# Loads of the mixture's first weights issued in the mixer's tail, and the context's work moved to other rounds of the mixture

## The diff under test

The mixer's memory is laid out anew, so that three more tiles at its upper end are dead once the last attention heads have been multiplied. The loads of the shared gate and of six tiles of rounds 0 and 1 (gate 0, up 0, gate 1) are issued there, between the first and the second tile of w_out; both down tiles of round 1 are issued before the ids are waited for. The ring of the rounds behind keeps its size, 10 slots in the first layer and 11 in the second. The context's rows, and in the second layer the tensors that were kept, are loaded after the ids. The context's jobs go to other rounds (for the projections now 5, 10, 13, 15, 17, 19; before 2, 6, 7, 10, 15, 17), the second layer's heads as well, and the shared expert's down product stands one round later. The core of the diff:

```diff
-            if i >= NRING + NAPART and weights.fresh is not None:
-                ended(sp, weights.fresh, "pe", "act", "dve")
-                weights.fresh = None
...
+        def load_apart(sp, i, key, used, src):
+
+            turn, weights.turn, size, weights.size = weights.turn, i, weights.size, len(tiles)
+            load(sp, key, used, src)
+            weights.turn, weights.size = turn, size
...
-                (self.hT, self.PQ, self.PQt, self.Z, self.GS, self.qT, self.kT, self.oaT, self.obT, self.yT,
-                 self.PP, self.PT, self.gain, self.tabs, self.sg, self.sbv, self.lg, self.lb, self.ws, self.TM) = carve(
-                    0, 2048, 1536, 1280, 2048, 4096, 1024, 512, 1024, 1024, 2048, 8 * 256, 2 * 512, 640, 256,
-                    512, 512, 1024, 1024, 1024, 1536)
+                (self.yT, self.PQt, self.sg, self.tabs, self.lg, self.lb, self.PQ, self.TM, self.sbv, self.GS, self.Z, self.kT,
+                 self.oaT, self.obT, self.gain, self.ws) = carve(
+                    0, 2048, 1280, 512, 256, 1024, 1024, 1536, 1536, 512, 4096, 2048, 512, 1024, 1024, 640, 1024,
+                    end=ARENA - NEXTRA * 2048)
+                self.hT, self.PP, self.PT, self.qT = carve(
+                    ARENA - NEXTRA * 2048, 2048, 8 * 256, 2 * 512, 1024, end=ARENA - (NAHEAD + 1) * 2048)
...
+        FRONT = [(name, r, e) for name, r in (("w_gate", 0), ("w_up", 0), ("w_gate", 1)) for e in places_of(r)]
+        assert len(FRONT) == NEXTRA - 1
...
-            for i in range(4):
+            load(sp, ("w_out", l, 0), ("mixed", l, 0, 1), D["w_out"][l, 0])
+            for i in range(NRING + NAPART, NRING + NEXTRA):
+                weights.used[i] = [(("mixer", l), "values", 3, 0)]
+            load_apart(sp, NRING, ("ws_gate", l), ("shared gate", l), D["ws_gate"][l])
+            for i, (name, r, e) in enumerate(FRONT):
+                load_apart(sp, NRING + 1 + i, (name, l, e), (name[2:], l, r), expert_rows(sp, name, l, e))
+            for i in range(1, 4):
                 load(sp, ("w_out", l, i), ("mixed", l, i, 1), D["w_out"][l, i])
...
+                act.wait_ge(*at["c kept"])
...
+                dve.wait_ge(*at["c kept"])
...
-        PIECE_ROUNDS = {1: [("rows", 0), ("rows", 1), ("rows", 2)], 2: [("rows", 3), ("qkv", 4)], 3: [("keys", 0), ("keys", 1)],
-                        6: [("qkv", 5)], 7: [("qkv", 0)], 9: [("queries", 0)], 10: [("qkv", 1)], 12: [("queries", 1)], 15: [("qkv", 2)],
-                        16: [("queries", 2)], 17: [("qkv", 3)], 18: [("queries", 3)]}
+        PIECE_ROUNDS = {4: [("rows", 0), ("rows", 1), ("rows", 2)], 5: [("rows", 3), ("qkv", 4)], 6: [("keys", 0), ("keys", 1)],
+                        10: [("qkv", 5)], 13: [("qkv", 0)], 14: [("queries", 0)], 15: [("qkv", 1)], 16: [("queries", 1)],
+                        17: [("qkv", 2)], 18: [("queries", 2)], 19: [("qkv", 3)], 20: [("queries", 3)]}
         HEAD_ROUNDS = {}
-        for a, p in enumerate((1, 3, 7, 10, 14, 16, 18, 21)):
-            q = {3: 6, 7: 9, 10: 12}.get(p, p + 1)
+        for a, (p, q) in enumerate(((3, 4), (6, 7), (9, 10), (12, 14), (15, 16), (17, 18), (19, 20), (21, 22))):
...
-            weights.size, weights.turn, weights.fresh = NRING + EXTRA[l], NRING, ("mixer", l)
-            load(sp, ("ws_gate", l), ("shared gate", l), D["ws_gate"][l])
+            weights.size, weights.turn = NRING + EXTRA[l], 0
             for p, new, _, _ in rounds(l):
                 if new == 2:
                     ended(sp, ("mixer", l), "pe", "act", "dve")
-                    if l:
-                        sp.wait_ge(*at["c kept"])
-                        sp.dma_start(gates[:, 0:1024], kept[:, 2048:3072]).then_inc(*tables["rows"](None, 16))
-                        sp.dma_start(CX.rows, kept[:, 0:2048]).then_inc(*tables["rows"]("c queries kept", 16))
-                    else:
-                        sp.dma_start(CX.rv, D["ctx"].rearrange("(t p) n -> p t n", p=128)).then_inc(*tables["rows"]("rows", 16))
                     sp.wait_ge(*at["ids", l])
-                    if l:
-                        sp.wait_ge(*at["scores", l])
-                        sp.dma_start(rw, kept[:, 3072:3584]).then_inc(*tables["rows"]("c values kept", 16))
-                if new is not None:
+                if new is not None and new > 1:
                     for e in places_of(new):
                         load(sp, ("w_gate", l, e), ("gate", l, new), expert_rows(sp, "w_gate", l, e))
+                if new == 2 and l:
+                    sp.wait_ge(*at["c kept"])
+                    sp.dma_start(gates[:, 0:1024], kept[:, 2048:3072]).then_inc(*tables["rows"](None, 16))
+                    sp.wait_ge(*at["scores", l])
+                    sp.dma_start(rw, kept[:, 3072:3584]).then_inc(*tables["rows"]("c values kept", 16))
+                if new == 3 and l:
+                    sp.wait_ge(*at["gate", l, 1])
+                    sp.dma_start(CX.rows, kept[:, 0:2048]).then_inc(*tables["rows"]("c queries kept", 16))
+                if new == 4 and not l:
+                    sp.wait_ge(*at["gate", l, 1])
+                    sp.dma_start(CX.rv, D["ctx"].rearrange("(t p) n -> p t n", p=128)).then_inc(*tables["rows"]("rows", 16))
                 early_sp(sp, l, p, (0,))
-                if p >= 0:
+                if p >= 0 and p != 1:
                     for e in places_of(p):
                         load(sp, ("w_down", l, e), ("yd", l, p, 1), expert_rows(sp, "w_down", l, e))
-                if new is not None:
+                if new:
                     for e in places_of(new):
                         load(sp, ("w_up", l, e), ("up", l, new), expert_rows(sp, "w_up", l, e))
+                if p == 0:
+                    for e in places_of(1):
+                        load(sp, ("w_down", l, e), ("yd", l, 1, 1), expert_rows(sp, "w_down", l, e))
                 early_sp(sp, l, p, (1, 2))
...
+                if new == SHARE + 1:
...
-            if not l:
-                context_rows_act(act, do)
...
+                if p == 3 and not l:
+                    act.wait_ge(*at["gate", l, 1])
+                    context_rows_act(act, do)
...
-                if p < 0 and not l:
+                if p == 3 and not l:
                     context_rows_dve(dve, do)
```

More of the change, by code:

```diff
@@ L939, in __init__ @@
                 self.Zv = self.Z.rearrange("p (t n) -> p t n", t=2)
+                self.norms = arena[:, 6144:8192]
                 self.GSv = self.GS.rearrange("p (m t) -> p m t", m=16)
@@ L983, in norm_rows @@
             for i, name in enumerate(("ln2_g", "ln2_b")):
-                pool.dma_start(M.PP[:, i * 1024:i * 1024 + 1024], D[name][0].partition_broadcast(128)) \
+                pool.dma_start(M.norms[:, i * 1024:i * 1024 + 1024], D[name][0].partition_broadcast(128)) \
                     .then_inc(*tables["moe"]("ln2 rows" if i else None, 16))
@@ L1228, in mixer_dve @@
                     f = slice(t * 1024, t * 1024 + 1024)
-                    do.tt(XS[:, f], XS[:, f], M.PP[:, 0:1024], ALU.mult)
-                    do.tt(XS[:, f], XS[:, f], M.PP[:, 1024:2048], ALU.add)
+                    do.tt(XS[:, f], XS[:, f], M.norms[:, 0:1024], ALU.mult)
+                    do.tt(XS[:, f], XS[:, f], M.norms[:, 1024:2048], ALU.add)
             else:
```

## The program it belongs to

```python
def reference(x, c, ..., ctx_2, ...):
    x = first_block(x, c, ...)           # 2 layers: token_mixer, then moe_ffn, each with a layer norm
    return second_block(x, c_2, ctx_2, ...)

def first_block(x, c, ...):
    for l in range(DEPTH):
        ...
        y = token_mixer(h, w_in[l], ...)                 # attention branch + gated spatial branch
        x = layer_norm(ALPHA * x + gate1 * y, ln1_g[l], ln1_b[l])
        h = x * (1 + scale2) + shift2
        y = moe_ffn(h, router_w[l], router_bias[l], w_gate[l], w_up[l], w_down[l],
                    ws_gate[l], ws_up[l], ws_down[l])    # 64 experts of 1024x256, top 8, one shared
        x = layer_norm(ALPHA * x + gate2 * y, ln2_g[l], ln2_b[l])

def attention_mixer(h, hc, w_qkv, ...):                  # first layer of second_block
    qc, kc, vc = project(hc)                             # hc: normed context rows, needs no x
    ...
    s_cc = jnp.einsum('blhgd,bmhd->bhglm', qcg, kc).astype(F32) * scale
    ...
    yc = jnp.einsum('bhglm,bmhd->blhgd', pc, vc).reshape(B, L, D_MODEL) @ w_o
```

## Baseline

| | |
|---|---|
| median of 3 runs | 2985.43 us (2981.14 to 2989.08) |
| the profiled execution, its own time | 2987.12 us |
| its span in the profile | 2985.3 us |
| TensorE matmul busy | 2788.2 us (93%) |
| VectorE busy | 1609.2 us (54%) |
| ScalarE busy | 766.0 us (26%) |
| moved by the DMA engines | 717.28 MB, mean 240 GB/s |
| chain that ended last, by engine | PE 75%, DVE 11%, DMA 9%, ACT 3%, issue 2% |

### Profiler output for the unedited kernel

One profiled execution on the slowest core, in us unless ns is written; L12 is line 12 of the kernel. 1 busy time (PEld: TensorE's weight loads), 2 busy tenths in 40 slices (PEclk: granted clock), 3 DMA queues, 4 the chain that ended last, 5 costly groups with the idle time before them and its releaser, 6 DMA issues.

```text
span 2985.3 us, 65359 instructions
## 1 busy us (share of the span) xinstructions
PE 2788.2 (93%) x27428; PEld 2054.2 (69%) x27428; DVE 1609.2 (54%) x2814; ACT 766.0 (26%) x1408; POOL 410.5 (14%) x341
## 2 busy tenths in 40 slices
PE   7999999988989999998989899999998999899998
PEld 5768666655677856655567588844577888888973
DVE  3845333333463654444436478798757445555555
ACT  0122212121112133223213422200044424443210
POOL 1000000000000000000000036400023302444630
PEclk9999999999999999999999999999999999999999
DMA  9946999999984599999974035485430023001443
GB/s 392 374 184 239 407 395 410 391 421 420 408 336 143 221 391 418 414 407 420 420 283 155 1 129 172 168 314 191 141 120 4 4 91 135 4 18 32 156 168 113
DMA packets 102416, 717.28 MB, mean 240 GB/s; under 512 B 11648, under 2 KB 11936, under 8 KB 17888
## 3 DMA queue, kind: packets, MB, share of 16 engines
q1 hardware_dynamic: 98448, 700.03, 59.9%
q0 software_dynamic: 3664, 12.96, 1.3%
HBM read 710.06 MB, written 2.88 MB: 239 GB/s over the span
## 4 chain that ended last, share of the span: by engine, by line
PE 75%; DVE 11%; DMA 9%; ACT 3%; issue 2%; SPq 0%; POOL 0%; DVEq 0%; ACTq 0%; POOLq 0%
PE ps L229 16%; PE ps L1713 10%; PE ps L2267 9%; PE ps L2292 8%; DMA arena<-in_w_up 6%; DVE arena L162 5%; PE ps L3245 5%; PE ps L1742 5%; PE ps L2938 3%; PE ps L1810 2%; ACT arena L145 2%; PE ps L2660 1%; DMA arena<-in_w_in 1%; DVE arena L166 1%; DMA arena<-in_w_down 1%
## 5 line engine op out<-in xcount | busy, mean ns | idle before, releaser
L145 ACT ACTIVATE arena<-ps 128x512 f32<-128x512 f32 (+3 forms) x527 | 265.7, 504 | 1291.1 <-PE ps L229 276.6
L162 POOL TENSOR_TENSOR arena<-arena 128x512 f32<-128x512 f32 (+1 forms) x288 | 377.9, 1312 | 826.5 <-DVE arena L162 284.5
L229 PE MATMUL ps<-arena 128*128 128x256 f32 x2112 | 474.6, 385 | 16.0 <-DMA arena<-in_w_in 5.3
L229 PEld LDWEIGHTS ps<-arena 128*128 128x128 f32 x2112 | 402.5, 192 | 85.8 <-issue 11.2
L1713 PE MATMUL ps<-arena 128*32 128x256 f32 (+2 forms) x5120 | 395.2, 393 | 44.8 <-DMA arena<-in_w_up 33.8
L1713 PEld LDWEIGHTS ps<-arena 128*32 128x32 f32 (+2 forms) x5120 | 248.3, 121 | 194.5 <-issue 95.0
L162 DVE TENSOR_TENSOR arena<-ps,arena 128x256 f32<-128x256 f32 (+3 forms) x416 | 203.8, 490 | 236.9 <-PE ps L3245 88.4
L162 DVE TENSOR_TENSOR arena<-arena 128x512 f32<-128x512 f32 (+6 forms) x473 | 293.9, 621 | 61.0 <-PE ps L2292 36.0
L2267 PE MATMUL ps<-arena 128*128 128x256 f32 (+1 forms) x1792 | 298.5, 328 | 2.2 <-DVE arena L162 1.5
L2292 PE MATMUL ps<-arena 128*128 128x512 f32 x672 | 293.1, 593 | 2.5 <-DVE arena L162 2.5
L2267 PEld LDWEIGHTS ps<-arena 128*128 128x128 f32 x1792 | 270.0, 191 | 29.7 <-DVE arena L171 3.3
(11 more groups left out here) (292 smaller groups left out, 2908.4 us busy)
## 6 DMA issues: line engine op xcount, KB each, us to landing
arena<-in_w_gate SPq DMA_DIRECT2D x128, 1024.0 KB, 12.7
arena<-in_w_up SPq DMA_DIRECT2D x128, 1024.0 KB, 13.9
arena<-in_w_down SPq DMA_DIRECT2D x128, 1024.0 KB, 12.8
arena<-in_mlp SPq DMA_DIRECT2D x80, 1024.0 KB, 4.8
arena<-in_w_ada SPq DMA_DIRECT2D x48, 1024.0 KB, 13.1
arena<-in_ada SPq DMA_DIRECT2D x48, 1024.0 KB, 5.1
arena<-in_w_in SPq DMA_DIRECT2D x30, 1024.0 KB, 12.9
arena<-in_w_rkv SPq DMA_DIRECT2D x20, 1024.0 KB, 4.9
```

The lines of the kernel that those rows point to most:

```text
L145: self.e.activation(out, in_, func, bias=bias, scale=scale, **more).then_inc(*self.done(key))
L162: self.e.tensor_tensor(out, a, b, op).then_inc(*self.done(key))
L229: ins = pe.matmul(out, a, b, start=start and i == 0, stop=stop and i == len(pairs) - 1)
```

## Forecast, written ahead of the run

The prediction took both mixtures as limited by the weight stream, with stretches limited by TensorE. From 2985.4 us it took 2 (early loads), 5 (projections) and 1 (heads), giving 2977.4; it predicted 2977 us, between 2962 and 2990.

## On the chip

New time over old: 1.0124, so slower.

| | before | after |
|---|---|---|
| median | 2985.24 us | 3023.3 us |
| lowest to highest (4 runs each) | 2981.14 to 2989.08 us | 3013.83 to 3028.34 us |
| ratio, 95% interval | | 1.0124 (1.0099 to 1.0149) |
| the profiled execution | 2987.12 us | 3025.45 us |

The changed kernel is 1.2% slower, 38 us. The page of after: its span, TensorE's busy time, the DMA total, and the chain that ended last by engine.

What follows compares the result with a forecast made beforehand.

Steps and rivals of the forecast that it cites:

- its sentence on this part: Shared expert's down product a round later: fills idle TensorE time under a full DMA, by itself gives nothing.
- The early loads: Start of both mixtures: tiles loaded ahead fill time in which the queue stood still, counted as 1 us gain per layer.
- The context's projections: First mixture: two of six leave rounds where TensorE was the limit for rounds with slack, regaining 5 us.
- the shifted heads: Second layer, 1200 to 1300 us: 3.8 us of transfer lost there, of which moved heads may regain 1 us.
- DMA idle time of two windows: First mixture, 400 to 450 and 500 to 550 us: 9.9 us of transfer lost, half expected back.
- The feared way to a slower kernel: Rounds 13 to 20: packed projections make TensorE the limit, losing about 8 us, for 2993 us; slower by over 0.3%: 0.16.

## Afterwards

### Why the prediction was wrong

Forecast were 2977 us (2962 to 2990), 8 us below the kernel before; the measured 3023.3 us lie 38 us above it.

**The main cause: a slot of the ring held a round longer.** The change puts the shared expert's down product one round later on TensorE, but leaves the load of its tile where it was. The slot of that tile is then free only after that round, the queue on SyncE issues in order, and it stands in front of that slot: 26.9 us in the first layer and 28.1 us in the second, where it was 10.7 us in both. A ring of 10 slots holds 10.5 MB, which at the 422 GB/s that the trace shows is 25 us of transfer; what is still under way in it runs out during such a stop, and from 525 to 575 us the rate fell to 255 and 291 GB/s, where it was 332 and 422 before. That is 5.2 MB less, or 12 us at 422 GB/s (an estimate from these rates), in the first layer alone. In a stage limited by the stream that time does not come back: between round 11 and round 25 the changed kernel falls 10 us further behind the same kernel with the shared down put back in the first layer, and 13 us in the second. The later product alone, added to the kernel before, cost 26.6 us; taken out of the change it gave back 27.5 us; and with the tile's load and its multiplication by the gate moved a round later too, the later product cost nothing (2983.6 beside 2986.5 us).

The step of the prediction that failed is its sentence on this part: the later product "fills idle TensorE time under a full DMA, which by itself gives nothing". The sum had 0 us for this term; the runs showed 27 us of loss. The sentence looked at TensorE's time and at a window (650 to 700 us) that lies behind the place, and not at how long the product holds its operand. The row that would have told it was in the trace of before: SyncE already waited 10.7 us for this one product, its longest single wait from 500 to 560 us and the second longest of that mixture (the longest, 12.4 us, was for a product of the experts), with the DMA engines down to 332 GB/s from 525 to 550 us.

**The early loads** were taken as 1 us of gain in each layer. They lose. With the shared down back in its round the kernel takes 2995.8 us, some 9 us above before (ratio 1.0033, 1.0022 to 1.0045), and the context's rounds by themselves account for 2 us that are not clear of zero (1.0008, 0.9997 to 1.0018); the difference of about 7 us is left to the early loads, with the new places of the context's rows and of the kept tensors that belong to them. This is a subtraction: no kernel with the early loads and the old rounds of the context was run.

The traces put the loss of the early loads early in the mixtures: the kernel with early loads and new rounds starts round 7 of the first layer 0.7 us later than before, where the one with the new rounds alone starts it 7.5 us sooner; from round 0 to 11 of the second layer it loses 4.9 us, and the other nothing. The mixer's new memory layout is not to blame, as round 0 of the first layer starts within 1.6 us of before in both, and between the last round of the first mixture and round 0 of the second the loss does not grow (10.0 and 8.8 us). The time in which the queue stood idle, waiting for the ids of the experts, is real, but a ring of unchanged size does not turn it into a lead: the seven tiles come some 40 to 70 us sooner, their slots are freed when they always were (round 0 starts 1.3 us later than before), and the DMA engines stand idle later instead (118 GB/s from 250 to 275 us, 179 from 275 to 300, against 301 and 243 before). The prediction saw that the ring "has no more slots than before" and still counted a gain.

The two down tiles put in front of that wait are not the main reason: with them back behind it the kernel took 2998.6 us, though its trace shows some 4 us less of loss in the first layer. What remains as an explanation is argued and was not tried by itself: the context's rows (1.05 MB) and 1.57 MB of the kept tensors used to be read in idle time, in front of the wait for the ids, and are now read in the full stream, which is 2.5 and 3.7 us at 422 GB/s. Also, TensorE waits 3.0 us in round 4 for VectorE, which itself had stood for 2.95 us until ScalarE had the root over the context's rows; the kernel before, and the one with the new rounds alone, do not have this wait.

**The context's projections** were expected to give 5 us and the shifted heads 1 us. Measured alone they gave nothing (2988.6 beside 2986.5 us). The lead of 7 to 8 us up to round 11 was real, and gone at round 13, where a postponed projection (7.1 us on TensorE) and its tile come. The term failed because it counted DMA idle time of two windows as a gain, without a reason why it should be filled: at 400 to 450 us and 500 to 550 us the rates with the rounds changed are 369 and 371 GB/s, before 383 and 377. In the second of these windows there was no projection that could leave: in the kernel before the six projections start at 338, 405, 428, 481, 587 and 625 us, and what TensorE does between 513 and 533 us is the work of the shared expert. The dip at 525 to 550 us was SyncE's wait for the shared down product: with the product, its tile's load and its gating a round later the rate there is 419 GB/s in place of 332. The feared way to a slower kernel was TensorE limiting in rounds 13 to 20, where the new rounds put eight jobs of the context (the prediction counted seven). It did not come about either: with the new rounds alone, round 13 starts 1.3 us later than before and round 20 5.6 us sooner.

The Trainium skill, "DMA: Bandwidth & Descriptors", section "Where 436 GB/s comes from", puts the ceiling of the ports into SBUF at 435 GB/s; the 422 GB/s of these traces lie within 3% of it, and after each stop the rate was 420 GB/s again over 50 us and not more, so that the stream did not make up for a stop by running faster. The same section says that between HBM and SBUF the HBM side binds, at about 358 GB/s for a core; the 422 GB/s were measured on loads from HBM by a core that runs alone, and the measurement decides. The same page, section "Issuing engines are not separate DMA queues", says that issuing from several engines only saves the issuer's own time, "which is usually small". The trace agrees for the issue itself (0.34 us for one tile); what was lost here was not that time but the issuer's wait of 27 us in front of one semaphore, during which the DMA engines ran out of work. That a second issuer would have helped was not tried.

**What stays open:** how the 7 us of the early loads divide between the rows and kept tensors that moved behind the ids and the order in which slots come free. Also, the profiled execution of the kernel with the shared down back was 15.3 us behind at the last round of the second mixture and yet took 2987.2 us, as much as before, while the median of its seven runs is 2995.8 us. In it the granted clock from 2545 to 2850 us was 1.00, where the kernel before had 0.98; why is not known. So one execution does not settle effects of this size: by the starts of the rounds the early loads cost 14 us, by the medians 7.

### What to carry to other kernels

In an in-order load queue over a ring of slots, a consumer that is moved later moves the release of its slot, and everything behind that slot in the queue waits: move the load with it (a slot outside the ring might do as well; that was not tried). Before moving any consumer, look up the queue's waits by the product that ends them, in the stretch where it stands; a single wait of 10.7 us for one product showed where the stream was already thin. Loading ahead into a ring of the same size did not pay here: it changed which part of the idle time was used, and small tensors that used to fill that time ended up in the full stream.

### What the runs showed of the hardware

With the shared down product a round later and nothing else changed, the loss was nearly the same in both layers, 14 and 15 us by the starts of rounds 11 and 25, while the queue waited 17 and 21 us longer than before (27.9 and 32.1 us against 10.7 us): the transfers in flight hid 3 to 7 us of it. In the changed kernel the DMA engines moved 397 GB/s up to 540 us, 11 us after the last issue at 528.6 us, and 31, 3 and 0 GB/s in the next three windows of 5 us.

TensorE's clock fell where it waited for weights. In the changed kernel (window, busy time of each engine, granted PE clock, DMA share, GB/s):

```profile
505.00:510.00 5.00, 3.78 (x45) 1.33 (x40) 1.33 (x3) 0.26 (x1) 0.00 (x0) 1.00 1.02 421
510.00:515.00 5.00, 1.17 (x16) 0.39 (x12) 2.13 (x3) 0.99 (x2) 0.00 (x0) 0.86 1.02 423
515.00:520.00 5.00, 5.00 (x54) 2.57 (x50) 0.00 (x0) 0.00 (x0) 0.00 (x0) 0.50 1.02 423
```

It worked 3.78 and 1.17 us of 5, and the granted clock then was 0.50, the lower of its two levels (1.2 of 2.4 GHz), for the next 5 us; the 64 matmuls of one up product took 6.58 us there, where they take 3.66 us at 1.00. These waits came before the stop of the queue (528.6 to 556.3 us), during which TensorE was busy at 1.00, so this fall is not a consequence of it; the kernel with the shared down back shows 0.50 from 510 to 515 us too. Not every gap did it: the kernel before worked 1.81 us of 5 from 505 to 510 us, then 4.94, and stayed at 1.00.
